# Constants early, small vectors later: reordering the front of a transformer-layer kernel and storing a bias table in one DMA

**Trace summary.** The page is one execution under the profiler, slowest core; times in us unless marked ns, Lnnn a source line. Parts: engine busy times, 40 slices in busy tenths (PEclk is TensorE's granted clock), DMA queues, the critical chain, the costliest instruction groups (busy, mean ns, idle before and its releaser), DMA issues.

```text
span 752.1 us, 16052 instructions
## 1 busy us (share of the span) xinstructions
PE 601.6 (80%) x7336; PEld 460.9 (61%) x7336; DVE 263.3 (35%) x492; ACT 179.4 (24%) x304; POOL 35.5 (5%) x61
## 2 busy tenths in 40 slices
PE   3999998999999999998768767776767677557655
PEld 2979987888899998675434444444445444333333
DVE  4977967955366763424101000100010001000101
ACT  5347655333454354210000000000000000000000
POOL 4000000000004000000000000000000000000000
PEclk9999999999999999999978897898889888988898
DMA  9864630300855697799999999999999999999993
GB/s 284 273 195 159 206 113 3 114 3 4 342 218 181 221 375 316 313 429 425 421 427 425 425 421 428 426 423 424 425 427 424 425 426 426 421 425 427 424 420 114
DMA packets 38129, 240.23 MB, mean 319 GB/s; under 512 B 2812, under 2 KB 8156, under 8 KB 21676
## 3 DMA queue, kind: packets, MB, share of 16 engines
q1 hardware_dynamic: 34328, 233.62, 76.5%
q10 hardware_dynamic: 2756, 4.23, 1.8%
q0 software_dynamic: 976, 1.33, 0.7%
HBM read 238.11 MB, written 2.63 MB: 320 GB/s over the span
## 4 chain that ended last, share of the span: by engine, by line
PE 45%; DMA 43%; DVE 7%; issue 3%; SPq 1%; ACT 1%; DVEq 0%
PE bank L1382 22%; DMA ring<-in_w_up_dram 21%; DMA ring<-in_w_gate_dram 10%; PE bank L1860 8%; DMA reg<-in_w_gate_dram 6%; DMA reg<-in_w_up_dram 5%; PE bank L1886 2%; PE bank L1852 2%; DMA ring<-in_w_in_dram 1%; SPq L398 1%; PE bank L1597 1%; PE bank L1895 1%; DVE ring L1039 1%; PE bank L1443 1%; DVE wl L296 1%
## 5 line engine op out<-in xcount | busy, mean ns | idle before, releaser
L1860 PE MATMUL bank<-ring,reg 128*32 128x256 f32 x1248 | 133.9, 495 | 63.8 <-issue 29.6
L1860 PEld LDWEIGHTS bank<-ring,reg 128*32 128x32 f32 x1248 | 71.4, 141 | 101.8 <-issue 91.8
L1382 PE MATMUL bank<-xs,wh 128*128 128x256 f32 x640 | 118.9, 288 | 2.9 <-DVE xs L831 2.9
L1268 DVE TENSOR_TENSOR slab<-bank,reg 64x256 f32<-64x256 f32 x32 | 13.7, 427 | 281.4 <-ACT reg L764 281.3
L1382 PEld LDWEIGHTS bank<-xs,wh 128*128 128x128 f32 x640 | 101.0, 194 | 5.1 <-issue 4.2
L1382 PE MATMUL bank<-xs,wl 128*128 128x256 f32 x320 | 91.0, 284 | 0.0
L1860 PE MATMUL bank<-slab,reg 128*32 128x256 f32 x576 | 62.5, 504 | 31.0 <-DMA slab<-in_w_up_dram 12.1
L764 ACT ACTIVATE reg<-bank 64x256 f32<-64x256 f32 x32 | 12.0, 376 | 293.2 <-PE bank L1860 293.2
L296 DVE TENSOR_TENSOR wl<-ring,wh 128x2048 fp32r<-128x2048 f32 x28 | 63.9, 2290 | 18.8 <-ACT wh L291 18.4
L1860 PEld LDWEIGHTS bank<-slab,reg 128*32 128x32 f32 x576 | 32.6, 143 | 51.2 <-issue 47.3
L1382 PEld LDWEIGHTS bank<-xs,wl 128*128 128x128 f32 x320 | 61.9, 194 | 0.0
(11 more groups left out here) (326 smaller groups left out, 835.9 us busy)
## 6 DMA issues: line engine op xcount, KB each, us to landing
ring<-in_w_up_dram SPq DMA_DIRECT2D x20, 2048.0 KB, 38.8
ring<-in_w_down_dram SPq DMA_DIRECT2D x20, 2048.0 KB, 41.3
ring<-in_w_gate_dram SPq DMA_DIRECT2D x19, 2048.0 KB, 42.4
ring<-in_w_in_dram SPq DMA_DIRECT2D x9, 2048.0 KB, 8.3
slab<-in_w_up_dram SPq DMA_DIRECT2D x9, 2048.0 KB, 38.4
slab<-in_w_down_dram SPq DMA_DIRECT2D x9, 2048.0 KB, 41.8
slab<-in_w_gate_dram SPq DMA_DIRECT2D x9, 2048.0 KB, 41.4
reg<-in_w_gate_dram SPq DMA_DIRECT2D x4, 2048.0 KB, 43.0
```

Source lines behind the costliest of these rows:

```text
L1268: dve.tensor_tensor(hb, gu_bank[b][64:128, 0:256], sg, ALU.mult).then_inc(s["h"], 1)
L1382: ins = pe.matmul(bank_ap, stat[a], mov[b], start=(first and i == 0 and fresh), stop=(last and i == 2), skip_group_check=True)
L1860: ins = pe.matmul(gu_bank[b][32 * j:32 * j + 32, 0:256], xt[k], w[:, k, 256 * (j % 2):256 * (j % 2) + 256], start=(k == 0), stop=(k == KD ...
```

**Timings so far.**

| what | value |
|---|---|
| median of 3 runs | 754.76 us |
| the profiled execution | 753.95 us, span 752.1 us |
| span 0 to 25 us | TensorE busy 11.84, VectorE 14.72, ScalarE 11.28; DMA share 0.95 |
| 25 to 38.3 | TensorE 13.30 of 13.30, VectorE 11.76; DMA 0.75 |
| 38.3 to 45.6 | TensorE 7.30 of 7.30, VectorE 5.67; DMA 0.40 |
| 45.6 to 56.4 | TensorE 10.80 of 10.80, VectorE 7.39; DMA 0.75 |
| 56.4 to 95 | TensorE 38.60 of 38.60, VectorE 34.01; DMA 0.36 and 0.57 |
| 128 to 206 (scan and attention) | TensorE 74.28, VectorE 49.45; DMA 0.29 |
| 250 to 752 (mostly experts) | TensorE 370.98, VectorE 88.70; DMA 0.95, 397 GB/s |
| granted TensorE clock | 0.93 to 25 us, 1.00 from there to 250 us, 0.88 after |

**Task.**

```python
def reference(x, norm_mix_g, w_in, mu_x, w1, a1, g1, rel_bias, w_out, ...):   # T = 256 tokens, D = 1024
    xn = rms_norm(x, norm_mix_g)
    proj = xn @ w_in                       # 1024 -> 5120, float32
    r_p, k_p, v_p, q_m, k_m, v_m, gate_r, gate_m = split(proj)
    # RWKV branch: token shift, three low-rank (LoRA) inputs, scan over the tokens
    xx = token_shift(xn) - xn
    xw, xa, xg = xn + xx * mu_x[0], xn + xx * mu_x[1], xn + xx * mu_x[2]
    w = -softplus(-(w0 + tanh(xw @ w1) @ w2)) - 0.5
    a, g = sigmoid(a0 + (xa @ a1) @ a2), sigmoid(xg @ g1) @ g2
    y_r = rwkv7_scan(...)
    # attention branch: 8 heads, bias rel_bias[bucket(distance)] on the scores
    y_m = softmax(q @ k.T + rel) @ v
    h = sigmoid(gate_r) * (y_r @ w_br_rwkv) + sigmoid(gate_m) * (y_m @ w_br_moba)
    x = x + h @ w_out
    return x + hier_moe(rms_norm(x, norm_ffn_g), ...)   # 32 experts, 3 x 2 MB of weights each
```

**Change tried.** On SyncE's queue the second half of the first weight chunk and the masks are issued ahead of three small vectors. ScalarE does both of the first `pre_hi` before any part of `xh`. VectorE does `pre_lo(0)` before it scales the input, and after the last `xl` part does `pre_lo(1)`, `pre_lo(2)`, the copy to `VT`, the bias table and `BT`, and only then `xd_` and the three mixes. TensorE turns the vector rows after `project(0)` instead of before it. The bias table is written to its 128 copies straight from SBUF by one DMA, so `bias_table` is gone, and the later read waits for one completion in place of two.

```diff
--- before.py
+++ after.py
@@ -96,7 +96,7 @@
 
         sem_names = (
             "consts consts2 w_first gain vecs vecs2 lora_w lora2 biasc xre "
-            "rms0 xsn vecT gmixT gmix xT xnT xhi xlo xmix "
+            "rms0 xsn vecT gmixT gmix PT xT xnT xhi xlo xmix "
             "hi lo_d half projev "
             "vecmm vec vecst hank lora lt sgm loraout gout "
             "sq ssum qks qkn vtT vtok score nmx prob pnorm pT pTc av avc "
@@ -112,7 +112,6 @@
         slot_in = [ctx.enter_context(nc.semaphore(f"s_slot{i}")) for i in range(NR)]
         x_in = [ctx.enter_context(nc.semaphore(f"s_xin{i}")) for i in range(TT)]
 
-        bias_table = nc.dram_tensor("bias_table", [H, 384], F32).ap()
         bias_rows = nc.dram_tensor("bias_rows", [P, H, 384], F32).ap()
 
         def R(off, *dims, p0=0, p1=P):
@@ -353,14 +352,14 @@
             sp.dma_start(cst[:, C_EPS:NCONST], consts[:, C_EPS:NCONST]).then_inc(s["consts"], 16)
             first = w_in[0].rearrange("(k p) n -> p k n", p=P)[:, :, PCH[0]:PCH[0] + 512]
             sp.dma_start(half_view(0, "cols", 0), first[:, :, 0:256]).then_inc(s["w_first"], 16)
+            sp.dma_start(half_view(0, "cols", 1), first[:, :, 256:512]).then_inc(pre_in[0], 16)
+            sp.dma_start(cst[:, C_MK:C_EPS], consts[:, C_MK:C_EPS]).then_inc(s["consts2"], 16)
 
             def vec_in(v, row):
                 sp.dma_start(rows[row:row + CT, :], v.rearrange("a (n p) -> (a n) p", p=P)).then_inc(s["vecs"], 16)
 
             for v, row in ((w0, V_W0), (a0, V_A0), (k_k, V_KK)):
                 vec_in(v, row)
-            sp.dma_start(half_view(0, "cols", 1), first[:, :, 256:512]).then_inc(pre_in[0], 16)
-            sp.dma_start(cst[:, C_MK:C_EPS], consts[:, C_MK:C_EPS]).then_inc(s["consts2"], 16)
 
             def freed(c):
 
@@ -496,15 +495,11 @@
                 act.wait_ge(s["rms0"], a + 1)
             act.wait_ge(s["consts"], 32)
             act.activation(st_[:, 4:6], st_[:, 0:2], ACT.Sqrt, scale=1.0 / D, bias=eps).then_inc(s["rms0"], 1)
-            def x_hi(q):
+            pre_hi(act, 0)
+            pre_hi(act, 1)
+            for q in range(4):
                 act.wait_ge(s["xnT"], 2 * q + 2)
                 act.activation(xh[:, 2 * q:2 * q + 2], xnT[:, 2 * q:2 * q + 2, 1:T + 1], ACT.Copy).then_inc(s["xhi"], 1)
-
-            pre_hi(act, 0)
-            x_hi(0)
-            pre_hi(act, 1)
-            for q in range(1, 4):
-                x_hi(q)
             act.dma_start(R(O_YR, CW, p1=64), w2[0]).then_inc(s["lora2"], 16)
             act.dma_start(R(O_YR, CW, p0=64), a2[0]).then_inc(s["lora2"], 16)
             act.dma_start(R(O_YR + CW, CW), g2[0]).then_inc(s["lora2"], 16)
@@ -583,14 +578,11 @@
                 pre_hi(act, g + NB)
                 if g == 0:
                     act.wait_ge(s["vec"], 1)
-                    act.dma_start(bias_table[:, 0:NV], TAB).then_inc(s["vecst"], 16)
-                elif g == 1:
-                    act.wait_ge(s["vecst"], 16)
-                    act.dma_start(bias_rows[:, :, 0:NV], bcast(bias_table[:, 0:NV], 0, P)).then_inc(s["vecst"], 16)
+                    act.dma_start(bias_rows[:, :, 0:NV].rearrange("p h n -> h p n"), bcast(TAB, 1, P)).then_inc(s["vecst"], 16)
                 elif g == 2:
                     lora_hidden()
                 elif g == 7:
-                    act.wait_ge(s["vecst"], 32)
+                    act.wait_ge(s["vecst"], 16)
                     act.wait_ge(s["xmix"], 3)
                     act.dma_start(HK, bass.AP(bias_rows.tensor, P - 1, [[H * 384 - 1, P], [384, H], [1, 2 * P]]))\
                        .then_inc(s["hank"], 16)
@@ -818,28 +810,31 @@
             dve.wait_ge(s["consts"], 32)
             link(dve.memset(ES, 0.0))
             dve.tensor_copy(ES.rearrange("p (c n) -> p c n", c=CT)[:, :, 0:2], bcast(bones[:, HD - 1:HD + 1], 1, CT)).then_inc(s["bt"], 1)
-
-            def x_scaled(q):
+            pre_lo(dve, 0)
+
+            def xl_part(q):
+                dve.wait_ge(s["xhi"], q + 1)
+                dve.tensor_tensor(xl[:, 2 * q:2 * q + 2], xnT[:, 2 * q:2 * q + 2, 1:T + 1], xh[:, 2 * q:2 * q + 2].bitcast(F32),
+                                  ALU.subtract).then_inc(s["xlo"], 1)
+
+            for q in range(4):
                 dve.wait_ge(s["xT"], q + 1)
                 for k in (2 * q, 2 * q + 1):
                     dve.tensor_scalar(xnT[:, k, 1:T + 1], banks[2 + q][:, T * (k % 2):T * (k % 2) + T],
                                       gcol0[:, k:k + 1], None, ALU.mult).then_inc(s["xnT"], 1)
-
-            def xl_part(q):
-                dve.wait_ge(s["xhi"], q + 1)
-                dve.wait_ge(s["xnT"], 2 * q + 2)
-                dve.tensor_tensor(xl[:, 2 * q:2 * q + 2], xnT[:, 2 * q:2 * q + 2, 1:T + 1], xh[:, 2 * q:2 * q + 2].bitcast(F32),
-                                  ALU.subtract).then_inc(s["xlo"], 1)
-
-            x_scaled(0)
-            pre_lo(dve, 0)
-            for q in range(4):
-                if q < 3:
-                    x_scaled(q + 1)
-                xl_part(q)
+                if q >= 1:
+                    dve.wait_ge(s["xnT"], 2 * q)
+                    xl_part(q - 1)
+            dve.wait_ge(s["xnT"], KD)
+            xl_part(3)
+            pre_lo(dve, 1)
+            pre_lo(dve, 2)
             dve.wait_ge(s["vecT"], 1)
-            link(dve.tensor_copy(VT, banks[1][:, 0:NVEC]))
-            pre_lo(dve, 1)
+            flink(dve.tensor_copy(VT, banks[1][:, 0:NVEC]), "PT", 1)
+            dve.wait_ge(s["vecmm"], 1)
+            dve.tensor_tensor(TAB, banks[0][0:H, 0:NV], R(O_G + 384, NV, p1=H), ALU.add).then_inc(s["vec"], 1)
+            dve.wait_ge(s["bt"], 2)
+            dve.tensor_copy(BT.rearrange("p c n -> p (c n)"), banks[3][:, :]).then_inc(s["bt"], 1)
             dve.wait_ge(s["xnT"], KD)
             link(dve.tensor_tensor(xd_, xnT[:, :, 0:T], xnT[:, :, 1:T + 1], ALU.subtract))
             for i in range(3):
@@ -848,12 +843,6 @@
                                                    scalar=VT[:, V_MX + KD * i + k:V_MX + KD * i + k + 1],
                                                    in1=xnT[:, k, 1:T + 1], op0=ALU.mult, op1=ALU.add)
                 ins.then_inc(s["xmix"], 1)
-                if i == 0:
-                    pre_lo(dve, 2)
-                    dve.wait_ge(s["vecmm"], 1)
-                    dve.tensor_tensor(TAB, banks[0][0:H, 0:NV], R(O_G + 384, NV, p1=H), ALU.add).then_inc(s["vec"], 1)
-                    dve.wait_ge(s["bt"], 2)
-                    dve.tensor_copy(BT.rearrange("p c n -> p (c n)"), banks[3][:, :]).then_inc(s["bt"], 1)
             link(dve.tensor_scalar(gqk[:, 0:1], VT[:, V_QG:V_QG + 1], HD ** -0.5, None, ALU.mult))
             for p_ in pads:
                 link(dve.memset(p_[:, :, 0:1], 0.0))
@@ -1372,10 +1361,6 @@
                         o = T * (k % 2) + P * a
                         ins = pe.transpose(banks[2 + q][:, o:o + P], xin[:, a, P * k:P * k + P], ident)
                 ins.then_inc(s["xT"], 1)
-            pe.wait_ge(s["vecs"], 16 * 6)
-            pe.wait_ge(s["vecs2"], 16 * 7)
-            pe.transpose(banks[1][:, 0:NVEC], R(O_K, P, p1=NVEC), ident[0:NVEC, 0:NVEC]).then_inc(s["vecT"], 1)
-
             def passes(bank_ap, stat, mov, first, last, fresh):
 
                 for i, (a, b) in enumerate(((0, 0), (0, 1), (1, 0))):
@@ -1462,6 +1447,9 @@
             for g in range(12):
                 project(g)
                 if g == 0:
+                    pe.wait_ge(s["vecs"], 16 * 6)
+                    pe.wait_ge(s["vecs2"], 16 * 7)
+                    pe.transpose(banks[1][:, 0:NVEC], R(O_K, P, p1=NVEC), ident[0:NVEC, 0:NVEC]).then_inc(s["vecT"], 1)
                     pe.wait_ge(s["biasc"], 32)
                     pe.wait_ge(s["gmix"], 1)
                     pe.matmul(banks[0][0:H, 0:NV], R(O_G + 768, H, p1=32), R(O_G, NV, p1=32), start=True, stop=True)\
```

**Predicted.** Up to 113 us the kernel was taken as bound by TensorE, so its waits add to the end. Late mixes start group 3 5.2 us late: 754.8 plus 5.2 gives 760.0 us, range 756.5 to 762.8.

**Effect.** Change in run time: +2.4%.

The changed kernel took 773.88 us (median of 4 runs, 771.96 to 775.76) against 754.63 us before: 19.3 us more, ratio 1.024 with a 95% interval of 1.0215 to 1.0264. The forecast was 760.0 us, range 756.5 to 762.8.

What follows compares the result with a forecast made beforehand.

Steps and rivals of the forecast that it cites:

- lands long before its reader: Bias store: it lands long before its reader, so the saved DMA and its wait are worth nothing.
- The wait that the prediction did describe: VectorE's one moved wait: xd_ and all mixes come behind it, and the LoRA input waits for the second mix, to 42.3.
- VectorE's new gap before the remainder of group 2: VectorE reaches that remainder near 24 and stands idle for some 5.5 us; the remainder ends at 32.1.
- the second chunk rounded: Second weight chunk: lands at 27.8, rounding takes until 29.8, left unchanged despite the reordered SyncE queue.
- mixes ending at 45.5: VectorE's three mixes of 3.2 us each, behind xd_, end at 39.1, 42.3 and 45.5.
- The reordering alone: Late mixes, then masks, padding and the remainder of group 3: group 3 starts 5.2 us late in all.
- the LoRA input was to end at 49.6 us: LoRA input waits for the second mix, takes 3.60 and 3.65, ends at 49.6, not 45.58: 4.0 us.
- group 3 was forecast to start at 50.8 us: Behind the mixes, masks and padding take 3.0 and group 3's remainder 2.29, so group 3 starts at 50.8.
- nothing later gives the delay back: TensorE has no idle time from 25 us to 113 us, so what makes it wait there is added to the end.
- the bias store slows the chunk loads: One of two reasons given for slower by over 1%, the other TensorE's idle time costing clock; chance 0.16 together.

**Why the prediction was wrong.**

- The main cause of the 19.3 us is the bias store straight from SBUF. The prediction said that it "lands long before its reader", so the saved DMA and its wait are worth nothing. That is true of the reader, which is issued at 98 us, and it is the step that failed: I priced when the store is needed, not how long it holds the DMA engines and what else is issued meanwhile. It reads 1.57 MB out of eight neighbouring partitions at 49 GB/s, which is 32 us of half the engines at that rate, where the two-step store took about 6 us. The weight chunk issued at 50.6 us spreads over all engines. Half of it (1.05 MB) was moved by 58 us, in the 1.4 us after that nothing, and it took 22.5 us to land in place of about 8: the engines that carried the store did their half of it when the store was through, near 66 us. With only this store put into the kernel before, the time was 771.4 us (+16.3); with only the store put back in the changed kernel, it was 761.3 us (+6.2).
- Why one late chunk stops everything: ScalarE works its list in order, and the rounding of that chunk stands ahead of the LoRA sigmoids and the key squares. VectorE's scan waits for the sigmoids, and TensorE, which needed the squares, stood idle for 10.8 us; then it ran 1.4 us longer, at a granted clock of 0.88 in place of 1.00.
- Why the store is slow: a packet of 1532 bytes cost an engine 233 ns. Out of DRAM in the same order, on as many engines, it cost 65 ns. Out of 16 neighbouring partitions it cost 232 ns, with twice as many engines busy, and out of eight partitions that stand four apart 65 ns. So neither SBUF as a source nor the number of engines makes it slow: neighbouring partitions share a path. The rates (49 GB/s out of 8 neighbours, 97 out of 16, 199 out of the spread rows) fit a path of about 24.5 GB/s for each four partitions and also one of 49 GB/s for each eight; the runs do not tell these apart. The Trainium skill, page "SBUF — State Buffer", section "Door 1: The DMA port swizzle", states that partitions 0 to 3 are on one DMA port and 4 to 7 on another, with 27.6 GB/s measured for 0 to 3. That is the first of the two readings, and the runs agree with its figure within about a tenth. An estimate from that page of the Trainium skill, 1.57 MB over two ports of 27 GB/s, is 29 us.
- That only half of the engines take part follows from the shape of the store. The Trainium skill, page "DMA: Bandwidth & Descriptors", section "Why a DMA increments its semaphore by 16 and not by 1", states that a DMA runs on the largest number of engines, up to 16, that divides the slowest dimension of both its sides, which is eight here. The shares of 0.46 to 0.53 agree. The run out of DRAM in the same order (761.35 us, against 761.27 with the store put back) shows that this half alone would have done no harm.
- The wait that the prediction did describe, that of VectorE and then of the LoRA input, was there. VectorE's new gap before the remainder of group 2 (5.5 us forecast, 6.28 measured), the second chunk rounded at 28.0 (29.8 done, as forecast), and mixes ending at 45.5 (45.4) all came as said. The reordering alone was put at 5.2 us and cost 6.2. With the mixes back in their place it costs 2.2.
- Inside that sum one term was too small: the LoRA input was to end at 49.6 us and ended at 51.3. Its first half took 5.36 us in place of 3.67. TensorE had just waited 2.7 us for the mix, and the granted clock of 40 to 45 us was 0.82, a stretch that is partly at the lower of the two levels (1.2 of 2.4 GHz). It was the same in the kernels that store out of DRAM in the same order and out of 16 partitions, where TensorE had waited 2.5 and 3.0 us. With the store put back and with spread rows it had waited 1.9 and 2.4 us, the clock stayed 1.00 and the half took 3.67. Each is one execution of a kernel, so what decides it stays open. Little of the 1.7 us reaches the end: group 3 was forecast to start at 50.8 us, its remainder was ready at 50.6, and it started when the LoRA input ended, at 51.3.
- That nothing later gives the delay back held: 18.0 us of it stood at 98 us, and the end is 19.3 us later. The profiled executions add 2.5 us behind that; with the store put back alone they add 3.6 to a delay of 4.5, and with the spread rows they add nothing to one of 5.0. No run here separates this from the scatter between executions, which is 4 us and more.
- The range was wrong because it hardly held the store's cost: "the bias store slows the chunk loads" was named among the reasons for over 1% slower, and given no time.

**What to carry to other kernels.**

Price a DMA by its rate and its duration too, not only by when its data is needed: list what is issued while it is in flight, and what stands behind that in an engine's list. A broadcast out of eight or sixteen neighbouring SBUF partitions was slow here (49 and 97 GB/s). Going through DRAM gave 761.3 us for the kernel, and placing the source rows four partitions apart 761.6 us, in a kernel that leaves out the right bias (its rows hold two heads in turn, with the same sizes). Work that fills the wait for a transfer should stay there: putting the mixes behind the wait cost about 4 us.

**What was not expected of the hardware.**

Eight source rows in partitions 0 to 7 gave 49 GB/s, sixteen in 0 to 15 gave 97 GB/s, and eight in 0, 4, 8 to 28 gave 199 GB/s, for the same bytes in the same 1532-byte packets. And a 2 MB load beside such a store is hit by more than a fair share would say. With the store at 49 GB/s on half of the engines the load took 22.5 us in the changed kernel and 26.7 with only the store changed, in place of 8. The engines without the store had moved its first half (1.05 MB) 7.4 us after its issue; from 58 to 59.4 us the load sent no packet, and only the store's 47 were under way. Its second half came when the store was through: from 66 to 73 us the share was 0.53, with the other engines free. Later, with only the store changed, the two queues did send packets one for one (100 each from 61.5 to 65 us). What decides between the two, no run here shows.
